# The opening of a three-block kernel: the first modulation in two halves, and the first two units multiplied in two halves

## The diff under test

The four modulation blocks are joined in pairs: block 0 of the shift with block 2 of the scale gives the columns for contraction blocks 0 to 3 of `h`, block 1 with block 3 those for 4 to 7. `h` is made in two halves (`first_columns`, `first_rows`, `first_high`). Units 0 and 1 are loaded ahead of the second half of the modulation's weights, and their high parts are made by ScalarE between the two halves of `h`. TensorE multiplies contraction blocks 0 to 3 of both units, then makes the last two `mod_half`, with four further matmuls of 128x512 whose result is not used between them, and then multiplies blocks 4 to 7 of both units. Only then are the two units complete and evacuated. The scale's rows move from banks 4 and 5 to banks 4 and 6, and VectorE's running sum from PSUM bank 7 to the SBUF tile `gate_rows`.

```diff
--- before.py
+++ after.py
@@ -208,7 +208,8 @@
 
     turn("cond", 6)
     turn("stage", 6)
-    turn(("modc", 0, 0), 6)
+    for half in range(2):
+        turn(("first", half), 7)
 
     def ht_turns(n):
         for q in range(4):
@@ -502,6 +503,7 @@
 
 
         MOD_PE = (2, 3)
+        MOD_BANK = (4, 6)
         MOD_START = 2 * MOD_PE[0]
         SUM_FIRST = [4, 5]
         SUM_EARLY = [6, 7]
@@ -606,10 +608,10 @@
             for a in range(MOD_START):
                 load_ada(a)
                 load_mod(a)
-                if a == MOD_START - 2:
+                if a == MOD_START // 2 - 1:
                     sp_.dma_start(x[:, :, :], W["x"][0].rearrange("(t p) n -> p t n", p=P)).then_inc(x_in, 16)
-            for g in range(2):
-                load_unit(g)
+                    for g in range(2):
+                        load_unit(g)
             for a in SUM_FIRST:
                 load_ada(a)
             early = {G_KI: SUM_EARLY[0], G_QKV[DSA][0]: SUM_EARLY[1], G_QKV[DSA][2]: SUM_IDX, G_QKV[DSA][3]: SUM_ATT[0],
@@ -808,27 +810,6 @@
             def h_high(n, columns, scale, shift):
 
                 evacuated(act, columns)
-                if n == 0:
-
-                    def whole(q):
-                        o = full(act, ("ht", n, q))
-                        for kt in (2 * q, 2 * q + 1):
-                            ins = nc.scalar.activation(hf[:, kt, :], o[:, S * (kt % 2):S * (kt % 2 + 1)], ACT.Identity,
-                                                       scale=scale[:, kt:kt + 1], bias=shift[:, kt:kt + 1])
-                        ins.then_inc(free(("ht", n, q)), 1)
-
-                    def high(q):
-                        evacuated(act, ("ht", n, q))
-                        k = slice(2 * q, 2 * q + 2)
-                        nc.scalar.activation(hh[:, k, :], hf[:, k, :], ACT.Copy).then_inc(h_hi, 1)
-
-                    whole(1)
-                    high(0)
-                    high(1)
-                    whole(3)
-                    high(2)
-                    high(3)
-                    return
                 for q in range(4):
                     o = full(act, ("ht", n, q))
                     if q % 2:
@@ -842,6 +823,20 @@
                             ins = nc.scalar.activation(dst, src, ACT.Identity, scale=scale[:, kt:kt + 1],
                                                        bias=shift[:, kt:kt + 1])
                         ins.then_inc(h_hi, 1)
+
+            def first_high(half):
+
+                evacuated(act, ("first", half))
+                q = 2 * half + 1
+                o = full(act, ("ht", 0, q))
+                for kt in (2 * q, 2 * q + 1):
+                    ins = nc.scalar.activation(hf[:, kt, :], o[:, S * (kt % 2):S * (kt % 2 + 1)], ACT.Identity,
+                                               scale=modT[:, 0, 8 + kt:9 + kt], bias=modT[:, 0, kt:kt + 1])
+                ins.then_inc(free(("ht", 0, q)), 1)
+                for q in (2 * half, 2 * half + 1):
+                    evacuated(act, ("ht", 0, q))
+                    k = slice(2 * q, 2 * q + 2)
+                    nc.scalar.activation(hh[:, k, :], hf[:, k, :], ACT.Copy).then_inc(h_hi, 1)
 
             def evac(g, dst, scale=1.0, then=True):
                 b = unit_full(act, g)
@@ -980,12 +975,11 @@
             b = full(act, "cond")
             nc.scalar.activation(cond, b[:, 0:KD], ACT.Exp, scale=-1.0).then_inc(cond_exp, 1)
             for i, j in enumerate(MOD_PE):
-                if i == 1:
-                    hi_unit(0)
                 act.wait_ge(mod_done, 2 * i + 2)
-                nc.scalar.activation(accg[0:1, AC * j:AC * (j + 1)], bank[4 + i][0:1, :], ACT.Copy).then_inc(mod_row, 1)
-            h_high(0, ("modc", 0, 0), modT[:, 0, 8:16], modT[:, 0, 0:8])
-            hi_unit(1)
+                nc.scalar.activation(accg[0:1, AC * j:AC * (j + 1)], bank[MOD_BANK[i]][0:1, :], ACT.Copy).then_inc(mod_row, 1)
+                first_high(i)
+                for g in range(2) if i == 0 else ():
+                    hi_unit(g)
 
             for j in range(2):
                 evac(G_QI[j], qiT[:, 2 * j:2 * j + 2, :])
@@ -1375,14 +1369,10 @@
                 for i, part in enumerate(parts):
                     for j in js:
                         block = 6 * part + j // 4
-                        k = P
-                        if (layer, part) == (0, 0) and block in MOD_PE:
-                            k = 1
-                            pe.wait_ge(mod_row, MOD_PE.index(block) + 1)
-                        elif j % 4 == 0:
+                        if j % 4 == 0:
                             summed(pe, layer, block)
                         c = block_at(layer, block).start + P * (j % 4)
-                        mm = nc.tensor.matmul(o[:, 16 * i + j:16 * i + j + 1], accg[0:k, c:c + P], ones[0:k, 0:1],
+                        mm = nc.tensor.matmul(o[:, 16 * i + j:16 * i + j + 1], accg[:, c:c + P], ones[:, 0:1],
                                               start=True, stop=True)
                 if j == 15:
                     done(mm, name)
@@ -1393,7 +1383,7 @@
                 pe.wait_ge(mod_in[s], 16 * (i + 1))
                 for q in range(KD // 2):
                     kt = KD // 2 * s + q
-                    mm = nc.tensor.matmul(bank[4 + i][0:1, :], cond[:, kt:kt + 1], ada[2 + s][:, AC * q:AC * (q + 1)],
+                    mm = nc.tensor.matmul(bank[MOD_BANK[i]][0:1, :], cond[:, kt:kt + 1], ada[2 + s][:, AC * q:AC * (q + 1)],
                                           start=kt == 0, stop=kt == KD - 1)
                 mm.then_inc(mod_done, 1)
 
@@ -1530,22 +1520,66 @@
             mm = nc.tensor.transpose(o[:, 0:KD], stage_c, ident[0:KD, 0:KD])
             done(mm, "cond")
             evacuated(pe, "cond")
-            for half in range(3):
-                mod_half(half)
-
+            mod_half(0)
             pe.wait_ge(stage_in, 16 * len(STAGED))
             o = begin("stage")
             for i, n in enumerate((PCOLS, P, P, 72)):
                 mm = nc.tensor.transpose(o[:, P * i:P * i + n], stage[i][0:n, :], ident[0:n, 0:n])
             done(mm, "stage")
+            mod_half(1)
             pe.wait_ge(x_in, 16)
             transpose_rows(0, x)
 
-            mod_columns(0, (0,), js=[0, 1, 2, 3, 8, 9, 10, 11])
+            def first_columns(half):
+
+                o = begin(("first", half))
+                summed(pe, 0, half)
+                for j in range(4):
+                    c = block_at(0, half).start + P * j
+                    nc.tensor.matmul(o[:, j:j + 1], accg[:, c:c + P], ones[:, 0:1], start=True, stop=True)
+                pe.wait_ge(mod_row, half + 1)
+                for j in range(4):
+                    c = block_at(0, MOD_PE[half]).start + P * j
+                    mm = nc.tensor.matmul(o[:, 4 + j:5 + j], accg[0:1, c:c + P], ones[0:1, 0:1], start=True, stop=True)
+                done(mm, ("first", half))
+
+            def start_products(g, kt, weight, h, stop=False):
+
+                o, s = bank[4 + g % 2], g % 2
+                for i in range(2):
+                    a = slice(slot(g) + kt * UC + P * i, slot(g) + kt * UC + P * i + P)
+                    mm = nc.tensor.matmul(o[:, S * i:S * (i + 1)], weight[s][:, a], h[:, kt, :],
+                                          start=kt == 0 and i == 0 and weight is uh and h is hh, stop=stop and i == 1)
+                return mm
+
+            first_columns(0)
+            for g in G_QI:
+                unit_begin(g)
+                for kt in range(4):
+                    pe.wait_ge(h_hi, highs(0, kt))
+                    start_products(g, kt, uh, hh)
+                for kt in range(4):
+                    h_low_ready(0, kt)
+                    start_products(g, kt, uh, hl)
+                pe.wait_ge(lo_up, g + 1)
+                for kt in range(4):
+                    start_products(g, kt, ul, hh)
+            evacuated(pe, "stage")
+            mod_half(2)
+            for _ in range(4):
+                nc.tensor.matmul(bank[0][:, :], ident, x[:, 0, 0:512], start=True, stop=True)
             mod_half(3)
-            mod_columns(0, (0,), first=False, js=[4, 5, 6, 7, 12, 13, 14, 15])
-            first_units(0, G_QI[:1], low_last=True)
-            unit_cols(G_QI[1], hh, hl)
+            first_columns(1)
+            for kt in range(4, KD):
+                pe.wait_ge(h_hi, highs(0, kt))
+                for g in G_QI:
+                    start_products(g, kt, uh, hh)
+                    start_products(g, kt, ul, hh)
+            for g in G_QI:
+                for kt in range(4, KD):
+                    h_low_ready(0, kt)
+                    mm = start_products(g, kt, uh, hl, kt == KD - 1)
+                mm.then_inc(bank_full[4 + g % 2], 1)
 
             unit_cols(G_KI, hh, hl, blocks=(64, 0))
             unit_cols(G_QKV[DSA][0], hh, hl)
@@ -1852,16 +1886,14 @@
                             link.mark(ins)
                     ins.then_inc(free(("ht", n, q)), 1)
 
```

(53 more changed lines are left out.)

## The computation

```python
cond = jax.nn.silu(c)
for l in range(DEPTH):                                  # DEPTH = 2, d = 1024, SEQ = 256
    mod = (cond @ ada_w[l] + ada_b[l])[:, None, :]      # 1024 x 6144 weights per layer
    sh_m, sc_m, g_m, sh_f, sc_f, g_f = jnp.split(mod, 6, axis=-1)
    h = x * (1.0 + sc_m) + sh_m
    y = even_mixer(h, ...) if l % 2 == 0 else odd_mixer(h, ...)
    ...
# even_mixer
z = h @ w_in                                            # q, k, v, q_idx, k_idx, w_idx, gates
# DSA attention: score = relu(q_idx . k_idx) * w_idx, top 64 keys per query, then softmax attention
```

## Where the time went without the edit

| quantity | value |
|---|---|
| time, median of 3 runs | 1219.51 us (1218.22 to 1222.25) |
| profiled execution | 1214.65 us, span in the trace 1212.8 us |
| granted TensorE clock, mean of the span | 0.976 of full speed |
| TensorE busy | 1143.7 us (94%) |
| GpSimd busy | 831.9 us (69%) |
| ScalarE / VectorE busy | 583.9 us (48%) / 549.0 us (45%) |
| chain that ended last | PE 66%, DMA 8%, DVE 7%, ACT 7%, POOL 7%, issue 3% |

### Profiler output for the unedited kernel

The page is one execution under the profiler, slowest core; times in us unless marked ns, Lnnn a source line. Parts: engine busy times, 40 slices in busy tenths (PEclk is TensorE's granted clock), DMA queues, the critical chain, the costliest instruction groups (busy, mean ns, idle before and its releaser), DMA issues.

```text
span 1212.8 us, 21761 instructions
## 1 busy us (share of the span) xinstructions
PE 1143.7 (94%) x8143; PEld 1039.5 (86%) x8143; DVE 549.0 (45%) x1125; ACT 583.9 (48%) x878; POOL 831.9 (69%) x289
## 2 busy tenths in 40 slices
PE   6899899999999988999999988999999998999996
PEld 2899798999997877989999858999999987999995
DVE  4567778765568743593233370334111234111113
ACT  0445425545452554445455425556786543454451
POOL 3576559898873633698887637656656776988883
PEclk9899999999998988999999999999999999999998
DMA  9987598999993534497566414444444544666561
GB/s 338 314 278 207 192 306 251 343 334 313 310 305 132 140 94 140 141 310 243 168 196 181 130 35 139 140 140 139 128 151 139 186 146 122 208 190 190 178 188 67
DMA packets 253339, 238.01 MB, mean 196 GB/s; under 512 B 18059, under 2 KB 216512, under 8 KB 253280
## 3 DMA queue, kind: packets, MB, share of 16 engines
q1 hardware_dynamic: 234960, 198.70, 53.0%
q10 hardware_dynamic: 17712, 38.28, 8.9%
q0 software_dynamic: 608, 0.22, 0.1%
HBM read 236.12 MB, written 1.05 MB: 196 GB/s over the span
## 4 chain that ended last, share of the span: by engine, by line
PE 66%; DMA 8%; DVE 7%; ACT 7%; POOL 7%; issue 3%; SPq 1%; ACTq 0%; DVEq 0%; POOLq 0%
PE bank L1209 17%; PE bank L1210 16%; PE bank L1211 16%; POOL unit_lo L703 5%; DMA raw<-in_ev_w_in 4%; ACT unit_hi L799 3%; PE bank L1243 2%; PE bank L1234 2%; DMA ada<-in_ada_w 2%; PE bank L1270 1%; PE bank L1235 1%; PE bank L1263 1%; PE bank L1264 1%; PE bank L1426 1%; PE bank L1385 1%
## 5 line engine op out<-in xcount | busy, mean ns | idle before, releaser
L703 POOL TENSOR_TENSOR unit_lo<-raw,unit_hi 128x2048 fp32r<-128x2048 f32 (+4 forms) x88 | 348.0, 3958 | 228.1 <-ACT unit_hi L799 228.1
L1209 PE MATMUL bank<-h_hi,unit_hi 128*128 128x256 f32 x1152 | 327.4, 284 | 2.9 <-POOL unit_lo L738 2.9
L1210 PE MATMUL bank<-h_lo,unit_hi 128*128 128x256 f32 x1152 | 326.3, 283 | 0.0
L1211 PE MATMUL bank<-h_hi,unit_lo 128*128 128x256 f32 x1152 | 326.2, 283 | 0.0
L738 POOL TENSOR_TENSOR unit_lo<-raw,unit_hi 128x2048 fp32r<-128x2048 f32 (+1 forms) x70 | 257.0, 3671 | 66.3 <-ACT unit_hi L945 64.9
L1209 PEld LDWEIGHTS bank<-h_hi,unit_hi 128*128 128x128 f32 x1152 | 221.2, 192 | 8.6 <-issue 5.6
L1210 PEld LDWEIGHTS bank<-h_lo,unit_hi 128*128 128x128 f32 x1152 | 221.2, 192 | 2.5
L1211 PEld LDWEIGHTS bank<-h_hi,unit_lo 128*128 128x128 f32 x1152 | 221.2, 192 | 0.0
L799 ACT ACTIVATE unit_hi<-raw 128x2048 fp32r<-128x2048 f32 (+4 forms) x98 | 163.2, 1666 | 112.1 <-PE bank L1211 32.8
L741 POOL TENSOR_TENSOR down<-raw_down,down 128x1024 fp32r<-128x1024 f32 x70 | 176.0, 2514 | 0.0
L2027 DVE SCALAR_TENSOR_TENSOR work<-bank,cols,work 128x254 f32<-128x254 f32 (+1 forms) x176 | 72.6, 474 | 139.6 <-ACT work L932 139.5
(11 more groups left out here) (325 smaller groups left out, 2201.0 us busy)
## 6 DMA issues: line engine op xcount, KB each, us to landing
raw<-in_ffn_w_up SPq DMA_DIRECT2D x88, 512.0 KB, 5.2
raw<-in_w_in SPq DMA_DIRECT2D x60, 512.0 KB, 4.6
raw_down<-in_ffn_w_down SPq DMA_DIRECT2D x44, 512.0 KB, 5.1
ada<-in_ada_w ACTq DMA_DIRECT2D x16, 1024.0 KB, 6.8
raw<-in_w_up SPq DMA_DIRECT2D x64, 256.0 KB, 3.0
raw_down<-in_w_down SPq DMA_DIRECT2D x32, 512.0 KB, 3.5
raw<-in_ev_w_in SPq DMA_DIRECT2D x28, 512.0 KB, 5.2
att<-in_ada_w ACTq DMA_DIRECT2D x14, 1024.0 KB, 8.1
```

The lines of the kernel that those rows point to most:

```text
L703: nc.gpsimd.tensor_tensor(ul[g % 2][:, w], raw[g % 2][:, w], uh[g % 2][:, w].bitcast(F32), ALU.subtract).then_inc(lo_up, 1)
L1209: nc.tensor.matmul(o, sh, mh, start=first, stop=False)
L1210: nc.tensor.matmul(o, sh, ml, start=False, stop=False)
L1211: return nc.tensor.matmul(o, sl, mh, start=False, stop=last)
```

## Expected

The units' ring on two raw buffers sets the time from about 40 to 120 us; it starts 9 to 14 us later, less about 2 us for fewer collisions: some 11 us slower, 1230.5 us, range 1223 to 1237.

## Timing with the edit

The edit cost 1.8% of the run time.

The changed kernel takes 1240.40 us (median of 4 runs, 1239.53 to 1240.68); the kernel before, timed beside it, 1218.87 us (1216.20 to 1222.25). The ratio is 1.0178 with a 95% interval of 1.0153 to 1.0202: slower by 21.5 us. The profiled execution took 1239.53 us.

The account below looks back on a forecast made before the run.

Parts of the forecast that it names:

- the units' ring on two raw buffers: Sets the time from about 40 to 120 us: ScalarE 1.9, GpSimd 4.6, reload 5.3, about 12.3 us a turn.
- the low part of the second unit, 8 us earlier than before: On GpSimd, ends near 39 us where it ended at 47.4; the gain of 8 us isn't used.
- the ring's start: High parts of units 2 and 3 on ScalarE, forecast to begin the ring 9 to 14 us later.
- second low part ends: GpSimd's low part of unit 1 ends near 39 us, with ScalarE free near 27.5.
- modulation halves and unused matmuls end: TensorE, from 39: two modulation halves of 3.6 us and four unused matmuls, about 3.6 more, to 50.
- first product of the second half: On TensorE: copy, columns and second half of h add some 4 us to the 50, giving 54.
- units 0 and 1 complete: On TensorE: 48 products at 2.08 us for 16 add 6 us, giving 60.
- high part of unit 3 starts: On ScalarE, moves from 53.1 to 62 to 66 us; its load waits behind modulation half 6, near 60.
- taken back by fewer collisions: Transfers of later modulation halves collide less with the units' loads: about 2 us taken back.

## Review

### Why the prediction was right in direction and wrong in size

The prediction said: slower by some 11 us (1230.5, range 1223 to 1237), since the second half of the modulation is made on TensorE only behind the low part of the second unit, so that the units' ring on two raw buffers (high part on ScalarE, low part on GpSimd, reload) starts later. The kernel took 1240.4 us, 21.5 over before and outside the range.

**The main cause.** The changed kernel puts the second half of the first modulation behind the first half's products on TensorE, and these wait for GpSimd. The second low part is made at 39.0 us; TensorE, which waited 0.9 us for the first and 1.8 for the second, then needs 13.6 us for the last of those products, two modulation halves and four unused matmuls. The second half of `h` starts at 55.0 us, units 0 and 1 are complete at 64.2 instead of 49.5, and the low part of unit 3 starts at 72.1 instead of 55.1. With TensorE's order mended, the unused matmuls taken out, VectorE's sum back in PSUM and unit 3 loaded ahead of modulation half 6, the kernel took 1.0001 of the time before (0.9979 to 1.0024), with the halves and the new load order still in it. TensorE's order alone gave back 10.7 us, the unused matmuls alone 9.1, unit 3's load 6.8 and the sum 6.3. These four sum to 33, more than the 21 that they give back together: they lie on one chain and overlap, and each comes with some us of uncertainty. At the low part of unit 13, past the loads of this stage, the traces show less of each: 7.5, 6.2, 4.2 and 3.9 us.

**What held.** That the low part of the second unit, 8 us earlier than before, wouldn't help: it ended at 39.0, as forecast, and nothing behind it started early, because ScalarE makes the next high parts only behind the evacuation of these two units.

**The step that failed** is the sum of the ring's start, put at 9 to 14 us later; it was 17.0. Its own terms came to 9 to 13 us for the two high parts, so 7 to 11 with the 2 us that it took back for fewer collisions, and "some 11" was the top of that. The terms:

| step | predicted | measured |
|---|---|---|
| second low part ends | 39 | 39.0 |
| modulation halves and unused matmuls end | 50 | 52.6 |
| first product of the second half | 54 | 56.7 |
| units 0 and 1 complete | 60 | 64.2 |
| high part of unit 3 starts | 62 to 66 | 70.1 |
| taken back by fewer collisions | -2 | +1.3 |

The modulation halves were put too early for two reasons. The last products of the first half, 1.3 us behind the second low part, were left out of the sum; and the halves were priced at TensorE's full clock, while the first of them, behind the wait of 1.8 us for GpSimd and these products, took 5.03 us instead of 3.6. The products of the second half were priced at the full clock as well, and after 2.2 us of waiting for `h` they began at the lower one. Changed kernel, the granted clock by stretch (the column after the five engines' busy times):

```profile
core 0: us, PE busy (x) PEld busy (x) DVE busy (x) ACT busy (x) POOL busy (x), PEclk, DMA share, GB/s
40.40:45.40 5.00, 5.00 (x10) 0.69 (x9) 2.28 (x4) 0.00 (x0) 0.00 (x0) 0.70 0.89 264
...
56.70:62.00 5.30, 5.29 (x31) 5.29 (x32) 4.99 (x8) 0.48 (x1) 0.00 (x0) 0.68 0.00 0
```

Both means, 0.70 and 0.68, are a mixture of the two levels, 1.2 GHz first and 2.4 GHz after. They cost about 1.5 us in the first stretch and 1.5 in the second (7.5 us of products instead of 6; with TensorE's modulation halves moved ahead of the low-part products they took 6.0 at a granted clock of 1.00).

The largest miss was the high part of unit 3, 4 to 8 us, and its load set it. The prediction saw that this load is issued behind modulation half 6, which waits for VectorE, near 60, but set the high part at 62 to 66. Worked out along the chain it is: last part of `h` at 58.1, the sum of half 4 until 61.1, the issue of both, and 8.0 us to land with the 1 MB of half 6 just ahead in the queue, where the same unit's load took 5.3 before; together 70.1. With unit 3 loaded ahead of half 6 its low part still started at 68.1 instead of 72.1, and 0.7 us of that is an earlier start of that execution: the load's place is some 3 of the 17 us, the rest is the late end of units 0 and 1.

The last term had the wrong sign: from the low part of unit 3 to that of unit 13 the ring took 67.8 us instead of 66.4, and the delay grew from 17.0 to 18.3. In the profiled pair it was 21.3 at the first layer norm, behind a load of an output-projection unit that took 13.3 us, with a modulation load issued 0.1 us ahead of it. The kernel with the four edits together has a load of 13.7 us there and is no slower than before, so the 3 us between 18.3 and 21.5 stay open.

**The rivals.** That the new load order alone made the kernel slow falls short: put into the kernel before by itself it costs 6.7 us (1.0019 to 1.0080), and together with halves in a good order nothing that can be measured. That multiplying in two halves itself costs is not borne out: in the mended kernel halves and load order together cost at most 0.24%. That VectorE's long sums are the cause is not borne out by the trace, in which VectorE waits 11.8 us for TensorE behind them; but the run without them was 6.3 us faster where about 2 us are accounted for by that, so a share of theirs stays open, as does how the gains divide among the four edits. One of these, unit 3's load ahead of half 6, wasn't tried in the kernel before; there half 6 didn't hold that load back, which was issued at 47.39 as its buffer came free.

### What to carry to other kernels

When work is split in two so that the first half can start early, ask in each engine's fixed order what now stands ahead of the second half: here it was products that GpSimd let begin only at 39 us, and the early start had no taker. Follow a delay through every queue that it holds up, in order of time, and add what each transfer has ahead of it, instead of pricing the first engine alone. Give matmuls behind a wait two prices, one at each level of the clock that the traces show: here the same modulation half took 5.03 us in one run and 3.5 in another.

### What the runs showed of the hardware

While GpSimd made the low parts from SBUF, VectorE's sums with two SBUF inputs took 4.92 and 4.94 us instead of 0.75, each about as long as one of GpSimd's operations; with the running sum in PSUM they took 0.76 beside the same GpSimd work, and GpSimd's two operations 9.10 us instead of 9.55. The Trainium skill, "SBUF — State Buffer", section "SBUF: two separate sides", says that a VectorE operation with two SBUF inputs and a GpSimd operation that reads SBUF share one pair of ports, which whichever starts first holds for its whole length while the other waits. By that rule the trace agrees: the blocked sums last as long as the GpSimd operations, and the sums from PSUM aren't blocked.

The four matmuls that kept TensorE busy between the two modulation halves gave nothing back: without them the next half took 3.5 us, as with them, at a granted clock of 1.00 in both.

TensorE's granted clock was lower behind some short waits and not behind others. In the changed kernel a modulation half behind a wait of 1.84 us and 1.3 us of products took 5.03 us, at a mean of 0.70; with VectorE's sum put back in PSUM the wait was 1.40 us, and the same half took 3.5 us at 1.00. Behind a wait of 2.15 us for the second half of `h` the products began at the lower level, 1.2 GHz, in both of these kernels (0.50 in the first 1.8 us of them in the second). What decides it isn't shown.
